# A key tensor loaded with 96 partition rows instead of 94

**Trace summary.** The page is one execution under the profiler, slowest core; times in us unless marked ns, Lnnn a source line. Parts: engine busy times, 40 slices in busy tenths (PEclk is TensorE's granted clock), DMA queues, the critical chain, the costliest instruction groups (busy, mean ns, idle before and its releaser), DMA issues.

```text
span 1122.1 us, 8970 instructions; the slowest of 8 cores (1117.7 to 1122.1 us)
## 1 busy us (share of the span) xinstructions
PE 798.5 (71%) x3782; PEld 315.2 (28%) x3782; DVE 141.1 (13%) x473; ACT 128.7 (11%) x261; POOL 16.0 (1%) x66
## 2 busy tenths in 40 slices
PE   2289999999993666767656666676666666666665
PEld 2287767423320111212212121321111111221211
DVE  0133431001110101102110000300010102100000
ACT  1162301002000110111110000101010101110000
POOL 0000000000010000000000000000000000000000
PEclk6589999999996999999999999899999999999999
DMA  2886999599999999999999999999999999999997
GB/s 70 221 268 222 333 337 332 202 314 340 345 339 171 337 336 345 345 330 347 341 315 345 338 338 343 340 336 343 343 338 338 342 334 342 341 331 336 342 342 245
DMA packets 50128, 351.94 MB, mean 314 GB/s; under 512 B 5776, under 2 KB 5984, under 8 KB 9896
## 3 DMA queue, kind: packets, MB, share of 16 engines
q1 hardware_dynamic: 49352, 348.36, 93.3%
q0 software_dynamic: 736, 3.01, 1.1%
HBM read 348.09 MB, written 3.31 MB: 313 GB/s over the span
## 4 chain that ended last, share of the span: by engine, by line
DMA 70%; PE 28%; DVE 1%; SPq 1%; ACT 0%; issue 0%; DVEq 0%
DMA ring<-in_weights 44%; DMA late_slot<-in_weights 17%; PE bank L385 15%; DMA ring<-in_tails 5%; DMA x_all<-in_x_all 4%; PE bank L568 3%; PE bank L642 2%; PE bank L643 2%; PE bank L644 2%; PE bank L583 2%; PE bank L681 1%; SPq L326 1%; PE bank L509 0%; PE bank L451 0%; PE bank L774 0%
## 5 line engine op out<-in xcount | busy, mean ns | idle before, releaser
L385 PE MATMUL bank<-ring,uT 128*64 128x512 f32 (+1 forms) x1432 | 342.4, 605 | 143.2 <-DMA ring<-in_weights 128.6
L385 PE MATMUL bank<-ring,hT 128*64 128x512 f32 x568 | 140.0, 613 | 79.8 <-DMA ring<-in_weights 79.8
L385 PEld LDWEIGHTS bank<-ring,uT 128*64 128x64 f32 x1432 | 91.7, 138 | 370.1 <-DMA ring<-in_weights 209.3
L385 PEld LDWEIGHTS bank<-ring,hT 128*64 128x64 f32 x568 | 41.5, 138 | 176.5 <-issue 175.9
L385 PE MATMUL bank<-late_slot,uT 128*64 128x512 f32 (+1 forms) x280 | 66.6, 596 | 28.8 <-DMA late_slot<-in_weights 26.1
L1237 DVE COPY gate_ext<-par_b 128x8 f32<-128x8 f32 (+1 forms) x22 | 3.7, 169 | 418.5 <-PE bank L692 374.8
L953 ACT ACTIVATE tapped<-gate_ext,par_b 128x66 f32<-128x66 f32 x86 | 31.0, 431 | 188.6 <-DVE gate_ext L1239 188.6
L946 ACT ACTIVATE gate_tok<-bank,stat 128x512 f32<-128x512 f32 (+1 forms) x22 | 13.8, 674 | 249.3 <-PE bank L385 249.3
L1244 DVE SCALAR_TENSOR_TENSOR tapped<-gate_ext,par_b,tapped 128x66 f32<-128x66 f32 x172 | 37.9, 282 | 33.3 <-ACT tapped L953 32.6
L642 PE MATMUL bank<-u_high,w_high 128*128 128x282 f32 x128 | 39.2, 307 | 0.0
L385 PE MATMUL bank<-late_slot,hT 128*64 128x512 f32 x120 | 29.1, 602 | 14.2 <-DMA late_slot<-in_weights 14.2
(11 more groups left out here) (220 smaller groups left out, 421.9 us busy)
## 6 DMA issues: line engine op xcount, KB each, us to landing
ring<-in_weights SPq DMA_DIRECT2D x203, 1024.0 KB, 31.9
ring<-in_mix SPq DMA_DIRECT2D x49, 1024.0 KB, 12.3
late_slot<-in_weights SPq DMA_DIRECT2D x46, 1024.0 KB, 31.8
ring<-in_tails SPq DMA_DIRECT2D x14, 768.0 KB, 28.4
early_slot<-in_mix SPq DMA_DIRECT2D x9, 1024.0 KB, 8.5
late_slot<-in_mix SPq DMA_DIRECT2D x4, 1024.0 KB, 8.7
x_all<-in_x_all SPq DMA_DIRECT2D x4, 564.0 KB
c_state<-in_state_c SPq DMA_DIRECT2D x1, 2048.0 KB, 16.5
```

Source lines behind the costliest of these rows:

```text
L385: m = pe.matmul(out[TW * j:TW * j + TW, 0:rhs[j].shape[-1]], lhs[j], rhs[j], start=first, stop=last)
```

**Starting point.**

| of the span | before |
|---|---|
| time, median | 1154.47 us |
| span of the profiled execution | 1122.1 us |
| TensorE matmul busy | 798.5 us (71%) |
| VectorE busy | 141.1 us (13%) |
| ScalarE busy | 128.7 us (11%) |
| bytes moved by DMA | 351.94 MB, mean 314 GB/s |
| share of the chain that ended last: DMA | 70% |
| share of the chain that ended last: TensorE | 28% |
| of the chain: DMA into `x_all` | 4% |

**Task.**

```python
def trunk(x, ...):
    for layer in range(DEPTH):
        u = rms_norm(x, norm_mix[layer])
        if layer % 2 == 0:
            y, (C, n, m) = mlstm_mixer(u, ...)     # q, k, v, o, gates = split(u @ w_in)
        else:
            y, pbuf = pool_mixer(u, ...)
        x = x + y
        u = rms_norm(x, norm_ffn[layer])
        y, cbuf = conv_ffn(u, ...)                 # (silu(conv(u @ w_g)) * (u @ w_a)) @ w_down
        x = x + y
    out = rms_norm(x, norm_final)
```

**Patch.**

`x_all` gets 96 rows in DRAM and its loads write 96 partition rows. The two added rows hold zeros. All reads still take the first 94 rows, so no computing instruction changes its shape. The tile in on-chip memory had 128 partitions before and has them still.

```diff
 TK = -(-(NP + NS) // NKT)
+TKP = -(-TK // 16) * 16
...
-INPUTS = dict(x_win=[P, FOLD], x_all=[TK, NKT * D], par_a=[P, NCA], par_b=[P, NCB], par_r=[H, NCR], par_s=[P, NCS],
+INPUTS = dict(x_win=[P, FOLD], x_all=[TKP, NKT * D], par_a=[P, NCA], par_b=[P, NCB], par_r=[H, NCR], par_s=[P, NCS],
...
-        xa = xa_[0:TK, :].rearrange("p (q i d) -> p q i d", q=4, i=NKT)
+        xa_rows = xa_[0:TKP, :].rearrange("p (q i d) -> p q i d", q=4, i=NKT)
+        xa = xa_rows[0:TK]
...
             for n in range(4):
-                sp.dma_start(xa[:, n], I["x_all"].rearrange("p (q i d) -> p q i d", q=4, i=NKT)[:, n]).then_inc(in_xa[n], 16)
+                sp.dma_start(xa_rows[:, n], I["x_all"].rearrange("p (q i d) -> p q i d", q=4, i=NKT)[:, n]).then_inc(in_xa[n], 16)
...
-            "in_x_all": np.ascontiguousarray(keys.reshape(NKT, TK, 4, CW).transpose(1, 2, 0, 3).reshape(TK, NKT * D)),
+            "in_x_all": np.concatenate([keys.reshape(NKT, TK, 4, CW).transpose(1, 2, 0, 3).reshape(TK, NKT * D),
+                                        np.zeros((TKP - TK, NKT * D), np.float32)], 0),
```

**Outcome.** Change in run time: -3.3%.

| | before | after |
|---|---|---|
| time, median | 1155.44 us (1154.29 to 1157.22) | 1117.28 us (1114.61 to 1119.03) |
| ratio | | 0.967, 95% interval 0.9645 to 0.9694 |
| span of the profiled execution | 1122.1 us | 1114.0 us |
| first key product, slowest core | 63.84 us | 22.7 us |
| bytes moved by DMA | 351.94 MB | 351.99 MB |

The change saves 38.2 us of 1155.4; by the interval it is 35 to 41 us.

The account below looks back on a forecast made before the run. It took the key tensor's loads to bound the head and DMA transfers to bound the kernel after 100 us. A gain of 31 to 38 us, taken as 35, gave 1119.5 us, range 1111 to 1128.

Parts of the forecast that it names:

- two of sixteen engines: Head, 15 to 32 us: DMA share 0.13 at 52 GB/s, read as 94 rows (2 x 47) dealt to two engines in equal lots.
- the 9 us of transfer: Head: parameters and the 2.36 MB of 96 rows take 9 us at 280 GB/s and land near 13 us.
- 280 was taken: Head: the rate in GB/s assumed for the 96-row loads, copied from the stretch of 48 to 60 us.
- 1.04 us had been taken for each: Head: TensorE's time to turn one column block; sixteen take 17 us, from near 7 us to near 25 us.
- 31 us for certain: Head: 9.4 MB moved by 60 us would take 29 us at 327 GB/s, so 31 us are saved.
- idle time of the DMA engines from 80 to 100 us: Stretch with DMA share 0.45, where full buffers wait; it can take up a slightly late stream, for the gain beyond 31 us.
- nothing later changes its length: After the head: the rest of the kernel keeps its length and moves earlier as a whole.
- The forecast of a slower time: Head: 96 rows stay on two engines, 1155.6 us, or fall to one, near 1205 us; chance of slower 0.01.

**Why the prediction was right.**

**The cause.** The kernel took 1117.28 us instead of 1155.44 us because the key tensor, four loads that TensorE waits for at the start, landed at 18.1 us instead of 59.7 us. A load of 94 rows ran on two of the sixteen DMA engines. On another chip, with the loads put back to 94 rows and all else of the change kept, the kernel took 1146.37 us against 1145.03 us before, with a DMA share of 0.13 (two sixteenths) at 52 GB/s between 15 and 32 us; with the same 94 rows moved as loads of 80 and 14 rows, and nothing padded, it took 1107.24 us. The prediction read "two of sixteen engines" from the 0.13 of the kernel before and inferred that 96 rows (6 x 16) would be dealt to all sixteen. The profile of after bears this out: from 7 to 15 us, while 96-row loads land, the DMA share is 0.99 at 213 GB/s.

The Trainium skill, page "DMA: Bandwidth & Descriptors", section "Why a DMA increments its semaphore by 16 and not by 1", says that a load takes as many engines as the largest number up to 16 that divides the slowest dimension (the first of size over 1) of both its access patterns, and names 96 partitions as a case of 16. By that rule 94 rows get two engines, and the trace agrees with its 0.13; 95 rows would get five, and a kernel with 95 rows took 1119.0 us, between 1145 us with two engines and 1107 us with the split loads, on the same chip.

**The head.** Forecast: the tensor lands near 13 us, the key products begin near 25 us, 38 us earlier. Measured on the slowest core: the last of the four loads landed at 18.1 us and the key products began at 22.7 us, 41 us earlier. So the start of the key products came out within 3 us by two errors of opposite sign, which is luck. The landing was 5 us late. Half of the first weight chunk (0.52 MB) is issued between the quarters and was left out of the 9 us of transfer; it is worth 1.9 us at 280 GB/s. The rate was lower too: 213 GB/s from 7 to 15 us, where 280 was taken. The turning of the column blocks was shorter than forecast: once the third quarter was there at 16.0 us, the last eight blocks followed without a wait for data in 6.7 us. TensorE was busy without a gap from 18 to 21 us, and then the granted clock of core 7 rose from 0.5 (1.2 GHz) to 1.0 (2.4 GHz) at about 21 us; the last blocks took 0.5 us in place of the 0.95 us just before, where 1.04 us had been taken for each.

A reading of the kernel before was off as well, though the time forecast does not use it. The prediction had the four loads go at 46 GB/s, 2.31 MB in 49.94 us. These 49.94 us begin only with the issue of the fourth load; the first was issued at 1.2 us, so the 2.31 MB took 58.5 us, 39 GB/s.

**What is kept of it.** Forecast: 31 to 38 us, taken as 35, because the later transfers bound the kernel. Measured: 38.2 us, just above the upper end, with an interval from 35 to 41 us. The limit was a sum over bytes: 9.4 MB by 60 us at 327 GB/s, "31 us for certain", and idle time of the DMA engines from 80 to 100 us for the rest. The profile of after moves 329 to 338 GB/s from 15 to 100 us, with a share of 1 from 80 to 100 us, so that idle time was used as forecast. It is not the only idle time, which the mean share of 0.98 after 100 us hides: on core 3 of before TensorE is busy for over 99% of the time from 60 to 260 us, and the share fell to 0.73 from 180 to 220 us:

```profile
180.00:220.00 40.00, 40.00 (x202) 24.21 (x202) 3.55 (x10) 4.22 (x11) 0.00 (x0) 1.00 0.73 246
```

So up to there TensorE sets the pace and not the transfers, and the whole head start passes through. On core 3 the key products ended at 97.1 us instead of 140.1 us, 43 us earlier, and near 270 us the cores that kept their clock were still 38 to 43 us ahead (the same matmul, counted in order).

How much of this is left at the end differs from chip to chip, so that the 38.2 us came out so near the forecast is in part luck. On this first chip the cores that kept their clock ended only some 29 us earlier (in the middle 1120.3 to 1090.8 us), less than the 31 us called certain; the loss comes after 300 us, so it is not true here that nothing later changes its length. On a second chip such cores went from about 1116 to about 1077 us, 39 us, with key products 42 to 44 us earlier (from 64.1 to 22.0 and 20.4 us on core 3 of the two chips). The slowest core, which the metric takes, gained 38.2 us on the first chip and 33 us on the second (1145.03 to 1111.59 us), where in three of six executions a few cores lost more clock than usual.

**What was not forecast.** On the way to the same sum the prediction missed that a slow load holds up the engine that issues it: four issues (5.9 us, 13.3 us for two, and 10.1 us) kept SyncE until 31 us. Freeing SyncE alone gains nothing: with the loads issued by ScalarE the weights flowed from the start (333 GB/s from 15 to 32 us), yet the kernel took 1172.87 us against 1145.03 us, as the key products began at 86 us. The likely reason, not shown by itself, is that the key tensor then shared its two engines with the weights. So the late arrival of the key tensor sets the head, and weights that come early do not shorten it.

**The other side.** The forecast of a slower time asked that 96 rows stay on two engines or fall to one. The DMA share of 0.88 in the first 15 us and of 1 from there to 100 us rules it out.

**What stays open.** In the profiled executions of the first chip the six cores that kept their clock ended 24 to 34 us earlier, core 3 for one 33.9 us (1121.3 to 1087.4 us), while its key products began 42 us earlier; on the second chip the same core ended at 1074.1 us. Between 300 and 500 us it moved 313 GB/s in the first and 327 GB/s in the second. Why the first was slower there was not tried. Nor are the single cores of the timed runs of before known on the first chip, so it is open how much of its 38.2 us is clock.

**What to carry to other kernels.**

Read the DMA share of the first stretches: here a share near a small multiple of 1/16 (0.13) while a tensor was awaited meant that few engines carried it, and the row count of that transfer is where to look. A share near 1 does not clear the load: with 95 rows it was 1.02 from 15 to 32 us, at only 247 GB/s, and the tensor still landed at 34.9 us. Try a row count that is a multiple of 16 for a large load, by rows of padding, or a split such as 80 + 14; here both gave a ratio of 0.967 to 0.968. What a faster head is worth at the end of a kernel bound by its transfers depends on whether the stream has idle time behind it. Read that by stretches, as a mean over the rest hides it: here the shares of 0.45 and 0.73 were enough, and 39 us of 42 to 44 us were kept on cores that kept their clock on the second chip.

**What the runs showed of the hardware that was not expected.**

- A transfer on few engines held up the queue that issues it: with 94 rows the fourth issue and the next chunk's took 11.4 and 10.1 us, with 96 rows 0.5 and 0.6 us, and fourteen engines had no work meanwhile. With ScalarE issuing the four loads, its own fourth issue took 8 us.
- A load on few engines came later still when other loads were in flight: with 95 rows the last of the four landed at 34.9 us, not at the 24 us estimated for five engines working for them alone, and with 94 rows issued from ScalarE the key products began at 86 us instead of 64 us.
- The granted clock of single cores falls to 0.81, between the two levels of 1.2 and 2.4 GHz, for some 150 us: on core 7 of the changed kernel the mean is 0.76 to 0.81 in each stretch from 100 to 260 us, where a product of 512 columns took 698 ns in place of 592 ns. Such a fall costs a core about 25 us of span, before and after the change alike. The Trainium skill, page "TensorE: Matmul & The Clock Gate", section "Part 1: The HAM clock gate (the "warmup" mystery)", tells of a limiter that takes a whole die to 13/16 (0.8125) once three of its cores run dense matmuls. The level agrees with the 0.81; the extent does not, since cores 6 and 7 fell while cores 4 and 5 of the same die had means of 0.968 and 0.972.
